# Where the scan's angle and sine tables are made, and how the taps reach the Toeplitz matrix, in a hybrid S5 and attention layer

## The edit

On GpSimd the three products and sums of the angles move ahead of the drive powers, so VectorE's two roundings to whole turns and the subtraction move ahead of pieces 2 and 3, ScalarE's two sines and the square come after the sixth `move`, and VectorE's last step on `cos` comes ahead of piece 5. The taps are copied from PSUM straight into the first 16 rows of the Toeplitz matrix, which must be zeroed before that; seven DMAs in place of eight spread them from there to the other rows. ScalarE's first `move_drive` no longer waits for those DMAs, as the taps no longer lie in `mixed`.

```diff
--- before.py
+++ after.py
@@ -990,7 +990,7 @@
             mixed = sb("mixed", [P, 10, D_SSM])
             sum_re, sum_im = (mixed[:, 8 + n, :].rearrange("p (g h) -> p g h", h=GROUP) for n in range(2))
             flat = mixed[:, :, :].rearrange("p a b -> p (a b)")
-            taps = flat[0:GROUP, 0:GROUPS * P].rearrange("p (g x) -> p g x", g=GROUPS)
+            taps = toeplitz[0:GROUP, :, :]
             by_group = lambda x: x.rearrange("p (g k) -> p g k", g=QUARTER)
             drive = [by_group(mixed[:, n, :]) for n in range(2)]
             turned = [by_group(mixed[:, 2 + n, :]) for n in range(2)]
@@ -1119,8 +1119,7 @@
                 sp.dma_start(self.v[0:CHUNK, 0, 1:, :], self.v[CHUNK:P, 1, 0:PAIRS - 1, :]).then_inc(v_shifted, 16)
                 sp.dma_start(self.v[CHUNK:P, 0, :, :], self.v[0:CHUNK, 1, :, :]).then_inc(v_shifted, 16)
                 sp.wait_ge(taps_ready, 1)
-                sp.wait_ge(tz_zeroed, 1)
-                for j in range(STEP):
+                for j in range(1, STEP):
                     sp.dma_start(toeplitz[j * GROUP:(j + 1) * GROUP, :, j * GROUP:], taps[:, :, 0:P - j * GROUP]).then_inc(
                         tz_loaded, 16)
                 sp.wait_ge(proj_done, last_use(4) + 1)
@@ -1248,7 +1247,8 @@
 
                 def outputs(q):
                     if q == 0:
-                        pe.wait_ge(tz_loaded, 16 * STEP)
+                        pe.wait_ge(tz_loaded, 16 * (STEP - 1))
+                        pe.wait_ge(taps_ready, 1)
                     pe.wait_ge(state_ready, q + 1)
                     if q >= 2:
                         pe.wait_ge(y_moved, q - 1)
@@ -1434,8 +1434,6 @@
 
                 def move_drive(q):
                     act.wait_ge(driven, q + 1)
-                    if q == 0:
-                        act.wait_ge(tz_loaded, 16 * STEP)
                     if q >= 2:
                         act.wait_ge(spread, q - 1)
                     nc.scalar.copy(drive[q % 2].rearrange("p g k -> p (g k)"), d_ps[:, q % 2, :]).then_inc(drive_moved, 1)
@@ -1472,6 +1470,11 @@
                 self.piece_hi(act, 4)
                 move(4)
                 move(5)
+                act.wait_ge(angle, 1)
+                nc.scalar.activation(cos[:, :, :], sin[:, :, :], ACT.Sin, scale=math.pi).then_inc(half_sin, 1)
+                act.wait_ge(half_sin, 1)
+                nc.scalar.activation(cos[:, :, :], cos[:, :, :], ACT.Square)
+                nc.scalar.activation(sin[:, :, :], sin[:, :, :], ACT.Sin, scale=6.2831845).then_inc(trig, 1)
                 self.square_piece(act, 5)
                 move(6)
                 self.piece_hi(act, 5)
@@ -1486,12 +1489,6 @@
                 move_drive(0)
                 move(10)
                 move_drive(1)
-
-                act.wait_ge(angle, 1)
-                nc.scalar.activation(cos[:, :, :], sin[:, :, :], ACT.Sin, scale=math.pi).then_inc(half_sin, 1)
-                act.wait_ge(half_sin, 1)
-                nc.scalar.activation(cos[:, :, :], cos[:, :, :], ACT.Square)
-                nc.scalar.activation(sin[:, :, :], sin[:, :, :], ACT.Sin, scale=6.2831845).then_inc(trig, 1)
                 move(11)
                 move_drive(2)
                 move(12)
@@ -1604,6 +1601,7 @@
 
                 def move_taps():
 
+                    v.wait_ge(tz_zeroed, 1)
                     for n in range(GROUPS // 4):
                         v.wait_ge(taps_done, n + 1)
                         nc.vector.tensor_copy(taps[:, 4 * n:4 * n + 4, :], y_ps[0:GROUP, n % 2, :].rearrange(
@@ -1686,22 +1684,22 @@
 
                 c.link(nc.vector.memset(rho[:, :, 0:1], 0.0))
                 ts(minus_sink[:, :], sink, -1.0, None, MUL, ALU.bypass)
+                whole_turns(0)
                 prepare(2)
+                whole_turns(1)
+                nc.vector.tensor_tensor(sin[:, :, :], sin[:, :, :], cos[:, :, :], SUB).then_inc(angle, 1)
                 prepare(3)
                 v.wait_ge(line_done, 1)
                 nc.vector.tensor_copy(line, y_ps[0:HEADS, 0, 0:LINE]).then_inc(line_ready, 1)
                 prepare(4)
                 output_powers()
                 v.wait_ge(ca_ready, 1)
+                v.wait_ge(trig, 1)
+                nc.vector.tensor_scalar(cos[:, :, :], cos[:, :, :], -2.0, 1.0, MUL, ADD).then_inc(tables_ready, 1)
                 prepare(5)
                 move_taps()
-                whole_turns(0)
                 first_state()
                 prepare(6)
-                whole_turns(1)
-                nc.vector.tensor_tensor(sin[:, :, :], sin[:, :, :], cos[:, :, :], SUB).then_inc(angle, 1)
-                v.wait_ge(trig, 1)
-                nc.vector.tensor_scalar(cos[:, :, :], cos[:, :, :], -2.0, 1.0, MUL, ADD).then_inc(tables_ready, 1)
                 v.wait_ge(tables_ready, 1)
 
 
@@ -1848,15 +1846,15 @@
                     nc.gpsimd.tensor_tensor(sc[:, n], sc[:, n], m[:, n, 0, :].unsqueeze(2).to_broadcast([P, 8, P]), MUL).then_inc(
                         normed, 1)
 
-                drive_powers(range(STEP - 1))
-                drive_powers(range(STEP - 1, STEP))
-                nc.gpsimd.tensor_tensor(g_in[:, :, STEP - 1, :], g_in[:, :, STEP - 1, :], tp, ADD).then_inc(g_ready, 1)
-                nc.gpsimd.memset(toeplitz[:, :, :], 0.0).then_inc(tz_zeroed, 1)
                 nc.gpsimd.tensor_tensor(ang, over_k(s(f"hi{STEP}")), ks, MUL).then_inc(wound, 1)
                 g.wait_ge(whole_ready, 1)
                 c.link(nc.gpsimd.tensor_tensor(ang, ang, whole, SUB))
                 c.link(nc.gpsimd.tensor_tensor(whole, over_k(s(f"lo{STEP}")), ks, MUL))
                 nc.gpsimd.tensor_tensor(ang, ang, whole, ADD).then_inc(wound, 1)
+                drive_powers(range(STEP - 1))
+                drive_powers(range(STEP - 1, STEP))
+                nc.gpsimd.tensor_tensor(g_in[:, :, STEP - 1, :], g_in[:, :, STEP - 1, :], tp, ADD).then_inc(g_ready, 1)
+                nc.gpsimd.memset(toeplitz[:, :, :], 0.0).then_inc(tz_zeroed, 1)
                 norm(0)
                 norm(1)
                 norm(2)
```

## What the kernel has to compute

```python
def _s5_branch(u, lam_re, lam_im, log_dt, b_re, b_im, c_re, c_im, d_skip, glu_w, glu_b):
    ...
    mag = jnp.exp(lam_re * dt)
    ab_re = mag * jnp.cos(lam_im * dt)
    ab_im = mag * jnp.sin(lam_im * dt)
    ...
    bu_re = jnp.einsum('blgh,gph->blgp', ug, bb_re)
    bu_im = jnp.einsum('blgh,gph->blgp', ug, bb_im)
    ...
    _, _, s_re, s_im = lax.associative_scan(_ssm_combine, (a_re, a_im, bu_re, bu_im), axis=1)
    y = (jnp.einsum('blgp,ghp->blgh', s_re, c_re.astype(f32))
         - jnp.einsum('blgp,ghp->blgh', s_im, c_im.astype(f32)))
    y = y.reshape(bsz, seq, D_SSM) + d_skip.astype(f32) * uf
    ...
def reference(...):
    z = _rmsnorm(h, norm_g[l]) @ w_in[l]
    u, g_ssm, q, k, v, g_attn = jnp.split(z, SPLITS, axis=-1)
    y_ssm = _s5_branch(u, ...) * jax.nn.silu(g_ssm)
    y_attn = _swa_branch(q, k, v, attn_sinks[l], rel_bias) * jax.nn.silu(g_attn)
    h = h + jnp.concatenate([y_ssm, y_attn], axis=-1) @ w_out[l]
    return _rmsnorm(h, final_norm_g)
```

## The kernel as it stood

| | before |
|---|---|
| median of 3 runs | 503.01 us (502.37 to 503.12) |
| the profiled execution, slowest core | 502.9 us (cores: 489.6 to 502.9) |
| TensorE matmul busy | 427.1 us (85%) |
| VectorE busy | 335.5 us (67%) |
| ScalarE busy | 245.9 us (49%) |
| GpSimd busy | 145.7 us (29%) |
| granted TensorE clock, mean of core 3 | 0.934 |

### Its profile

One profiled execution on the slowest core, in us unless ns is written; L12 is line 12 of the kernel. 1 busy time (PEld: TensorE's weight loads), 2 busy tenths in 40 slices (PEclk: granted clock), 3 DMA queues, 4 the chain that ended last, 5 costly groups with the idle time before them and its releaser, 6 DMA issues. The chain is left out here.

```text
span 502.9 us, 5885 instructions; the slowest of 8 cores (489.6 to 502.9 us)
## 1 busy us (share of the span) xinstructions
PE 427.1 (85%) x2099; PEld 298.3 (59%) x2099; DVE 335.5 (67%) x533; ACT 245.9 (49%) x423; POOL 145.7 (29%) x158
## 2 busy tenths in 40 slices
PE   0999958799999899889594998999889995399994
PEld 0878846678888678668441473665476763244442
DVE  1825367878745788976837588796787652949552
ACT  3667166478765444321235434536235578387221
POOL 0005000703336232387699800091000133100000
PEclk9999979989999999999987998999899758599999
DMA  7989587786977512040292135062322338000052
GB/s 171 351 269 241 131 243 166 203 243 236 268 239 229 189 42 85 0 168 0 84 87 83 17 60 186 0 94 86 105 45 46 67 116 308 26 1 0 1 171 80
DMA packets 30868, 64.63 MB, mean 129 GB/s; under 512 B 14984, under 2 KB 16680, under 8 KB 29288
## 3 DMA queue, kind: packets, MB, share of 16 engines
q1 hardware_dynamic: 30840, 64.27, 45.6%
HBM read 58.20 MB, written 4.61 MB: 125 GB/s over the span
## 5 line engine op out<-in xcount | busy, mean ns | idle before, releaser
L850 PE MATMUL past_acc<-past_w_hi,past_x_hi 128*128 128x512 f32 x256 | 106.9, 418 | 24.5 <-DVE past_w_lo L711 12.6
L850 PE MATMUL past_acc<-past_w_lo,past_x_hi 128*128 128x512 f32 x256 | 102.5, 400 | 0.0
L850 PE MATMUL past_acc<-past_w_hi,past_x_lo 128*128 128x512 f32 x256 | 102.4, 400 | 0.0
L1193 PE MATMUL own_acc<-all_weights 128*128 128x512 f16 x312 | 76.9, 408 | 5.9 <-PEq L266 5.3
L547 DVE TENSOR_TENSOR past_x_lo<-all_weights,past_x_hi 128x1024 fp32r<-128x1024 f32 x32 | 39.9, 1248 | 51.2 <-ACT past_x_hi L419 51.1
L850 PEld LDWEIGHTS past_acc<-past_w_hi,past_x_hi 128*128 128x128 f32 x256 | 50.0, 195 | 36.4 <-DVE past_x_lo L547 14.0
L1193 PEld LDWEIGHTS own_acc<-all_weights 128*128 128x128 f16 x312 | 32.2, 106 | 46.9 <-issue 16.3
L419 ACT CAST past_x_hi<-all_weights 128x1024 fp32r<-128x1024 f32 x32 | 33.3, 1041 | 50.9 <-DMA all_weights<-in_x_t 30.1
L850 PEld LDWEIGHTS past_acc<-past_w_hi,past_x_lo 128*128 128x128 f32 x256 | 49.6, 194 | 11.0
L850 PEld LDWEIGHTS past_acc<-past_w_lo,past_x_hi 128*128 128x128 f32 x256 | 49.9, 195 | 9.8
L246 ACT ACTIVATE all_weights<-all_weights,all_gain_scaled 128x256 f16<-128x256 f32 x56 | 25.9, 501 | 46.5 <-DVE all_top L234 25.0
(11 more groups left out here) (273 smaller groups left out, 723.3 us busy)
## 6 DMA issues: line engine op xcount, KB each, us to landing
all_weights<-in_x_t SPq DMA_DIRECT2D x32, 512.0 KB, 6.9
all_weights<-in_x_tok SPq DMA_DIRECT2D x32, 512.0 KB, 5.8
all_weights<-in_w SPq DMA_DIRECT2D x7, 1024.0 KB, 7.5
all_weights<-in_w_out SPq DMA_DIRECT2D x1, 2560.0 KB, 8.9
past_u<-in_w SPq DMA_DIRECT2D x4, 512.0 KB, 10.9
past_u<-rows SPq DMA_DIRECT2D x8, 256.0 KB, 9.1
own_cos<-in_x_tok SPq DMA_DIRECT2D x4, 512.0 KB, 7.5
out<-own_sin SPq DMA_DIRECT2D x8, 256.0 KB, 2.1
```

The costliest lines, as they stand in the source:

```text
L850: last = nc.tensor.matmul(acc[:, t % 3, :], x[:, t % 3, k, :], w[:, k, :], start=m == 0, stop=m == len(steps) - 1)
L1193: last = nc.tensor.matmul(out, w[:, k, c0:c0 + P], x[:, k, :], start=m == 0, stop=m == last_step)
```

## Timing with the edit

New time over old: 1.0183, so slower.

The changed kernel takes 511.38 us, median of four runs (510.18 to 512.79), against 503.06 us for the kernel before in the same comparison (502.37 to 503.57). The ratio is 1.0183 with a 95% interval of 1.0137 to 1.0229, so the change costs 8 to 9 us. The profiled execution spans 509.2 us on its slowest core (core 7; the cores took 500.2 to 509.2), against 502.9.

What follows compares the result with a forecast made beforehand. The prediction took VectorE's low halves, held up by GpSimd, to delay the line copy and through piece 5's load the taps by 11 us, with 2.5 taken back: 503 + 11 - 2.5 = 511.5 us, range 503.5 to 517.

Steps and rivals of the forecast that it cites:

- Slower, by about 8 us (forecast 511.5): Whole kernel: 503 + 11 - 2.5 = 511.5 us predicted; chance of slower 0.82.
- Two low halves of piece 2 wait for long GpSimd operations, +6.8: VectorE at piece 2: two low halves each wait for a GpSimd operation of about 4.6 us, 2 x (4.6 - 1.2) = +6.8 us.
- The other way: Piece 2: VectorE slips between GpSimd's long operations, TensorE's idle time hides the rest; 500.5 us; chance of faster 0.13.
- VectorE's second rounding and subtraction ahead of piece 3, +2: VectorE ahead of piece 3: rounding 1.2 us and subtraction 2.33, of which 1.9 hide in idle time; about +2 us.
- The last low halves of piece 3, +2.3: VectorE at piece 3: GpSimd's later drive powers slow the last three low halves, 3 x 0.76 = +2.3 us.
- The delay reaches the taps over the line copy, the bias copies and the load of piece 5: Before the taps: line copy 11 us late delays bias copies and piece 5's load; TensorE's small idle time passes 11 on.
- Only 2.5 us come back, since TensorE's list sets the time to the second turn: Scans start sooner, but TensorE must finish projection 12 before the second turn, where it waited only 2.84 us; -2.5 us.

## Looking back

### Why the kernel became slower, and where the prediction was right or wrong

The kernel went from 503.06 to 511.38 us (ratio 1.0183, interval 1.0137 to 1.0229), because GpSimd's table operations now stand ahead of its drive powers. VectorE, which is on the path there, is held up by GpSimd's operations: a low half takes 1.2 us beside GpSimd's products and 0.44 without them. GpSimd is through with the drive powers 51 us after the start of the own part in place of 30. With the three later of GpSimd's four table operations left out, and every other step kept where the change put it, the cores took 497.5 us in the mean against 494.3 for the kernel before, while by its traces the changed kernel lies 9.7 us above it (257.7 against 248.0 from the start of the own part to the end, means of the cores). At the start of piece 5 the changed kernel is 11.2 us late; 7.6 of this go away without those three operations, and 3.2 with VectorE's second rounding, its subtraction and its last step on the cosines put back behind the taps (and ScalarE's sines with them).

- **Slower, by about 8 us (forecast 511.5): it was.** The sum was +11 and -2.5. Measured from the start of the own part, the taps end 11.6 us late, 4.5 come back, and 2.6 are lost again later, 2.1 of them between the first and the fourth scores. The forecast total was +8.5; the medians of the slowest core differ by 8.3, the means of the cores by 9.7. That the total came out near was luck: in the mean of the cores 2.0 us more came back than forecast, and the later loss, which was not forecast, made up for it.
- **Two low halves of piece 2 wait for long GpSimd operations, +6.8: the mechanism was right.** The other way, in which VectorE slips in between them and the time falls to 500.5, did not come. The eight took 15.53 us against 9.65, +5.9. Of the four table operations two ran beside these low halves, one of 4.62 us and one of 3.67 in place of the 4.6 that the forecast took, which gives 8.29 - 2 x 1.2 = 5.9. Cut into four, the same GpSimd operations left piece 2 at 9.9 us.
- **VectorE's second rounding and subtraction ahead of piece 3, +2: undersized.** The gap between the low halves of pieces 2 and 3 grew by 2.9 us. The two steps took 2.09 and 3.06 us and not 1.2 and 2.33, since they too ran beside the drive powers.
- **The last low halves of piece 3, +2.3: right** (2.0). **The forecast left out piece 4**, whose eight low halves took 6.8 us in place of 4.1, since the drive powers reach it now. Idle time of 3.5 us between the line copy and piece 4 took up part of all this.
- **The delay reaches the taps over the line copy, the bias copies and the load of piece 5: this step failed.** The line copy did come 11.0 us late (293.64 against 282.67), and TensorE did wait 7.12 us for the squares of piece 5. But VectorE's own list was as late: piece 4, the powers of the output, and the last step on the cosines (1.24 us) ended at 320.86, when the scale of piece 5 could be had at 321.25. With that load issued ahead of the bias line, TensorE began the taps 6.5 us sooner and then waited 4.93 us for VectorE to copy them; the end did not move by 0.1 us. Two paths of equal length had been read as one. That VectorE's list alone is enough to carry the delay is shown by this; whether the load's path alone would be enough was not tried.
- **Only 2.5 us come back, since TensorE's list sets the time to the second turn: right, with the size too small.** It was 4.5: from the first transpose after the taps to the first output matmul 34.3 us in place of 38.8. With no table work at all the stretch took 34.3, so nothing was left to gain. About 20 us of table work had stood in VectorE's list between the taps and the first scan (steps of 1.2, 1.2, 2.3 and 1.3 us, 5.8 of waiting for ScalarE's sines, and 8.5 by which three operations were held up beside GpSimd), and they were never worth more. The forecast took one wait of 2.84 us and counted 2.5. There was another of 0.7 at the first turn, and after the long wait the clock fell to its lower level (0.50 from 362 to 365 us); from the first matmul after that wait to the first output matmul it took 2.8 us in place of 2.0. These three make 4.4, against the 4.3 that the two cores of the rows below show. TensorE at the second turn, before and then changed:

```profile
360.76 2.99 PE L1246 MATMUL own_j_ps<-own_mixed,all_cst 128*128 128x512 f32 x4 [2.34 <-DVE own_mixed L1640]
...
363.54 0.53 PE L1258 MATMUL own_y_ps<-past_u_own,own_toeplitz 128*128 128x64 f32 x2
```

```profile
368.79 1.88 PE L1245 MATMUL own_j_ps<-own_mixed,all_cst 128*128 128x512 f32 x4
...
370.75 0.41 PE L1258 MATMUL own_y_ps<-past_u_own,own_toeplitz 128*128 128x64 f32 x2
```

  The windows of TensorE at the second turn, before and then changed (duration, busy time of PE, PEld, DVE, ACT and POOL, granted clock as PEclk, DMA share, GB/s):

```profile
361.00:364.00 3.00, 3.00 (x7) 1.33 (x7) 2.60 (x5) 0.97 (x2) 0.00 (x0) 0.60 0.94 319
```

```profile
368.00:371.00 3.00, 2.92 (x12) 1.26 (x10) 0.94 (x2) 0.69 (x1) 0.00 (x0) 1.00 0.37 74
```

Now the wait has gone over to VectorE (changed kernel; idle before the operation, in brackets, and what ended it), and the turns run at the full clock:

```profile
356.96 0.68 DVE L1630 TENSOR_TENSOR own_mixed<-own_j_ps,own_sin 128x504 f32<-128x504 f32 x1 [6.52 <-PE own_j_ps L1245]
...
369.91 0.69 DVE L1644 TENSOR_TENSOR own_mixed<-own_mixed,own_j_ps 128x512 f32<-128x512 f32 x1 [7.58 <-PE own_j_ps L1245]
```

- **That TensorE's clock would move was not forecast.** Between the first and the fourth scores the kernel before took 12.5 us on four cores and 16.6 to 18.0 on the other four; the changed kernel took 16.6 to 17.6 on all eight. Core 0, 395 to 405 us, before and then changed:

```profile
395.00:405.00 10.00, 9.69 (x69) 6.63 (x69) 7.49 (x17) 9.19 (x44) 4.57 (x3) 1.00 0.45 145
```

```profile
395.00:405.00 10.00, 9.57 (x53) 9.23 (x54) 4.82 (x9) 6.87 (x35) 1.90 (x1) 0.60 0.39 112
```

  A granted share of 1.00 is 2.4 GHz and 0.50 is 1.2 GHz. From the first output matmul to the fourth scores the clock was at its lower level for 10 to 17 us on each of the twelve cores with the long stretch, partly ahead of the first scores, and for 3.4 to 4.1 us on the four with the short one. The slowest core of before was one of those that had the low clock there already, so this adds 2 us to the mean of the cores and little to the slowest. Why the clock falls there on more cores now is open. That the stretch is reached later does not explain it: with the three GpSimd operations left out the first output matmul came only 0.4 us later than before, and the stretch still took 16.8 to 17.2 us on all eight cores; with no table work at all it was reached 5.6 us sooner and took 16.8 to 18.1 on the six cores whose mean granted clock was 0.915 or more.

What the runs show of the contention agrees with the Trainium skill, "SBUF — State Buffer", section "Who interferes with whom": a VectorE instruction with two SBUF inputs contends with a GpSimd instruction that reads SBUF and not with one that only writes it, and whichever issues second blocks until the first is through. In the trace of the kernel before the low halves beside GpSimd's memset took 0.44 us, and those beside its products 1.2.

### What to carry to other kernels

Moving work off the end of a chain to an idle engine earlier is only free if that engine does not slow another one on the path: compare the duration of one operation beside the other engine and without it (here 1.2 and 0.44 us), and count for how many operations the overlap will last, not only at the place where the new work stands. Before believing in a gain, look at what the engine behind the chain has to do meanwhile: 20 us of table steps were hidden behind TensorE's list but for 4.5. And where two paths end within half a microsecond of each other, a wait that is seen on one of them doesn't make it the one that carries the delay.

### What the hardware showed that had not been expected

- Cutting a long GpSimd operation into short ones gives VectorE its pace back at that place (15.5 to 9.9 us for eight operations), but not the time: the first low half of piece 5 moved by only 0.4 us, and GpSimd itself was through 7 us later (58.3 in place of 51.1).
- The block goes both ways. A GpSimd product of 128x512, else 1.3 us, took 5.85 while VectorE made its operations of 128x4608.
- GpSimd's memset leaves VectorE's two-input low halves alone (0.44 us), but a VectorE scalar multiplication of only 128x8 beside it took 2.10 us, and 0.23 without GpSimd. That is what the Trainium skill, "SBUF — State Buffer", section "Who interferes with whom", says of `tensor_scalar`, which can enter a mode that takes both ports and then contends with GpSimd; the trace agrees.
